# Two transformer blocks on one core: another order for the last attention head and the branch product, and post norms made tile by tile

## What was changed

The post norms: squares are summed with two additions in place of a reduction over a strided view, and the last eight tiles go straight to the matmul by ones; the root's table is loaded ahead in the second one; the first four tiles are scaled, added and split one by one (`add_first`); all low parts are made tile by tile, without the scaled copies that ScalarE made; the first group of the next projection takes its parts as they come (`by_k`). `ffn` and `rkv` write their groups to the two halves of PSUM by turns, and their norm's mean goes to bank 3. With `by_k`, a unit waits for its whole low weight part. In the second attention's last step the exponentials come earlier, the output is made before the branch's first two units, and the sigmoid of the gates is done in three pieces, the first ahead of the branch's second unit.

```diff
+            pe.wait_ge(lo_ready, 2 * u + 2)
...
-                    if k % 2 == 0:
-                        pe.wait_ge(lo_ready, 2 * u + k // 2 + 1)
...
-        by_turns = [L[n] for n in ("branch", "w_o", "ffn2")]
+        by_turns = [L[n] for n in ("ffn", "rkv", "branch", "w_o", "ffn2")]
...
             def group_part(self, g):
-                n = self.tok.stop - self.tok.start
-                nc.vector.wait_ge(group_sq, 4 * self.nth + g + 1)
-                nc.vector.tensor_reduce(self.parts[:, g, 0:n],
-                                        self.squares[:, 4 * g:4 * g + 4, 0:n].rearrange("p k t -> p t k"),
-                                        AX, ALU.add).then_inc(group_sum, 1)
+                n, v = self.tok.stop - self.tok.start, nc.vector
+                v.wait_ge(group_sq, 4 * self.nth + g + 1)
+                one, two = self.squares[:, 4 * g:4 * g + 2, 0:n], self.squares[:, 4 * g + 2:4 * g + 4, 0:n]
+                v.tensor_tensor(one, one, two, ALU.add).then_inc(group_half, 1)
+                v.wait_ge(group_half, 4 * self.nth + g + 1)
+                v.tensor_tensor(self.parts[:, g, 0:n], one[:, 0], one[:, 1], ALU.add).then_inc(group_sum, 1)
...
+            def sqrt_table(self):
+                nc.scalar.activation(half_a0[:, 0:1], lam[:, 7:8], ACT.Sqrt)
...
             def part(self, g):
...
+                v.tensor_tensor(f_part[:, g], one[:, 0], one[:, 1], ALU.add).then_inc(post_part, 1)
...
             def mean_last(self):
-                for n in range(4):
-                    nc.tensor.wait_ge(post_sq, 7 * self.q + 4 + n)
-                    mm = nc.tensor.matmul(psum[:, POST_BANK[self.q], 0:SEQ], ones[:, :], f_sq[:, 12 + n],
-                                          start=False, stop=n == 3, skip_group_check=True)
+                for k in range(8, KT):
+                    nc.tensor.wait_ge(post_sq, 7 * self.q + (3 if k < 12 else k - 8))
+                    mm = nc.tensor.matmul(psum[:, POST_BANK[self.q], 0:SEQ], ones[:, :], f_sq[:, k],
+                                          start=False, stop=k == KT - 1, skip_group_check=True)
                 mm.then_inc(post_mean, 1)
...
+            def add_first(self):
+                v = nc.vector
+                v.wait_ge(post_gain, 4 * self.q + 1)
+                for k in range(5):
+                    if k < 4:
+                        v.tensor_tensor(f_gain[:, k], f_gain[:, k], rstd[:, X], ALU.mult) \
+                            .then_inc(post_scaled, 1)
+                        v.wait_ge(post_scaled, 7 * self.q + k + 1)
+                        v.tensor_tensor(res[:, k, X], res[:, k, X], f_gain[:, k], ALU.add) \
+                            .then_inc(post_added, 1)
+                    if k > 0:
+                        part_lo(self.nxt, res[:, k - 1, self.tok], k - 1, self.tok, self.gain_next(k - 1))
...
                 v.tensor_tensor(res[:, c, X], res[:, c, X], f_gain[:, c], ALU.add) \
                     .then_inc(post_added, 1)
             def hi(self, g):
-                s = nc.scalar
-                s.wait_ge(post_added, 4 * self.q + g + 1)
                 for k in range(4 * g, 4 * g + 4):
+                    nc.scalar.wait_ge(post_added, 7 * self.q + min(k + 1, g + 4))
                     part_hi(self.nxt, res[:, k, self.tok], k, self.tok, self.gain_next(k))
-                if g > 0:
...
             def lo(self, g):
-                v = nc.vector
-                if g == 0:
-                    for k in range(4):
-                        v.wait_ge(act_hi_ready, ACT_BASE[self.nxt] + k + 1)
-                        ins = v.scalar_tensor_tensor(out=act_lo[:, k, self.tok], in0=res[:, k, self.tok],
-                                                     scalar=self.gain_next(k),
-                                                     in1=act_hi[:, k, self.tok].bitcast(F32),
-                                                     op0=ALU.mult, op1=ALU.subtract)
-                else:
...
-                    ins = v.tensor_tensor(act_lo[:, c, self.tok], by_gain[g % 3][:, :, 0:n],
-                                          act_hi[:, c, self.tok].bitcast(F32), ALU.subtract)
-                ins.then_inc(act_lo_ready, 1)
-            def act_hooks(self):
-                return {1: [lambda: self.by_gain(3)],
-                        2: [lambda: self.hi(1), lambda: self.group_square(0)],
-                        3: [lambda: self.hi(2), lambda: self.group_square(1), lambda: self.group_square(2)],
-                        4: [lambda: self.hi(3), lambda: self.group_square(3), norm_rstd(self.norm, self.tok)]}
+                for k in range(4 * g, 4 * g + 4):
+                    part_lo(self.nxt, res[:, k, self.tok], k, self.tok, self.gain_next(k))
+            def act_first(self):
+                self.square_last()
+                self.std()
+                unit_hi(L[self.nxt], 0, 1)
+                self.hi(0)
+            def act_hooks(self, rstd_at):
+                return {1: [lambda: self.by_gain(3), lambda: self.hi(1), lambda: self.group_square(0)],
+                        3: [lambda: self.hi(2), lambda: self.group_square(1)],
+                        4: [lambda: self.hi(3), lambda: self.group_square(2), lambda: self.group_square(3)],
+                        rstd_at: [norm_rstd(self.norm, self.tok)]}
             def dve_hooks(self):
-                return {0: [self.rstd, lambda: self.add(0), lambda: self.add(1), lambda: self.lo(0)],
-                        2: [lambda: self.add(2), lambda: self.lo(1), lambda: self.group_part(0)],
-                        3: [lambda: self.add(3), lambda: self.lo(2), lambda: self.group_part(1),
-                            lambda: self.group_part(2)],
-                        4: [lambda: self.lo(3), lambda: self.group_part(3),
-                            norm_inv(self.norm, self.tok)]}
+                return {0: [self.rstd, self.add_first],
+                        1: [lambda: self.add(1)],
+                        2: [lambda: self.lo(1), lambda: self.add(2)],
+                        3: [lambda: self.lo(2), lambda: self.group_part(0), lambda: self.add(3)],
+                        4: [lambda: self.lo(3)] + [lambda g=g: self.group_part(g) for g in (1, 2, 3)]}
...
                 if j == 8:
-                    side(4)
+                    side(8)
+                    unit_lo(L["branch"], 0, 0)
                     for k in range(8):
                         part_lo("branch", y_src(k), k, X)
-                        if k == 3:
-                            unit_lo(L["branch"], 0, 0)
                     side()
                     continue
                 fs, fmx = fs_s[j % 2], fmx_s[:, j % 2]
...
+            for j in range(8):
+                side(4)
                 if j > 0:
...
-                    if j == 8:
-                        side()
-                        unit_hi(L["branch"], 0, 0)
-                        for k in range(8):
-                            part_hi("branch", y_src(k), k, X)
+                    values(j - 1)
+                    side(8)
+                    if j == 7:
+                        exps(7)
+                    weights(j - 1)
+                    if j == 7:
+                        unit_hi(L["branch"], 0, 0, [0])
+                    side(3)
+                    outs(j - 1)
+                    if j == 7:
+                        unit_hi(L["branch"], 0, 0, [1])
                     else:
-                        side(8)
...
-                    if j == 8:
-                        unit_hi(L["branch"], 0, 1)
-                        for k in range(8, 15):
-                            part_hi("branch", y_src(k), k, X)
-                    else:
-                        side(3)
...
-                    if j < 8:
                         side(FOX_LAST)
                 else:
                     side(5)
-                if j < 8:
...
+                if j < 7:
+                    exps(j)
+            weights(7)
+            values(7)
+            side()
+            for k in range(8):
+                part_hi("branch", y_src(k), k, X)
+            outs(7)
+            gates_sigmoid(0)
+            unit_hi(L["branch"], 0, 1)
+            for k in range(8, KT):
+                if k == KT - 1:
+                    s.wait_ge(*fa.after(("o", 7)))
+                part_hi("branch", y_src(k), k, X)
         def fox_pe(side):
...
+                if 0 < j < 8:
+                    values(j - 1)
+                    side(3)
                 if j < 8:
...
                                       ident)
                 mm.then_inc(*fp.did(("wt", j - 1)))
                 if j == 8:
-                    branch_first(1)
+                    values(7)
+                    side(4)
+                    pe.wait_ge(*fa.after(("v", 7)))
                 else:
                     side(3)
                 pe.wait_ge(*fa.after(("wt", j - 1)))
...
-                if j < 8:
+                if j < 7:
                     side(FOX_LAST)
+            side()
```

(128 more changed lines are left out.)

67 lines of the change are left out of this document (24 added, 43 removed).

## What the kernel has to compute

```python
def first_block(x, ...):
    ...
    mix = jnp.concatenate([a, c], axis=-1) @ w_out[l]
    x = x + rms_norm(mix, norm_mix_post[l])
    hn = rms_norm(x, norm_ffn_pre[l])
    f = (jax.nn.silu(hn @ w_gate[l]) * (hn @ w_up[l])) @ w_down[l]
    x = x + rms_norm(f, norm_ffn_post[l])
    return x

def _layer(h, n1, w_in, ...):          # second block; h is 16 meta tokens, then x
    xn = _rms(h, n1)
    proj = xn @ w_in
    z_rwkv, z_fox, z_gate = jnp.split(proj, (RWKV_COLS, RWKV_COLS + FOX_COLS), axis=-1)
    ...
    y_a = _rwkv7(z_rwkv, ...)
    y_b = _fox(z_fox, q_g, k_g, f_bias)   # the second attention, 16 heads of 64
    gates = jax.nn.sigmoid(z_gate.astype(F32)).astype(h.dtype)
    g_a, g_b = jnp.split(gates, 2, axis=-1)
    merged = g_a * (y_a @ w_a) + g_b * (y_b @ w_b)
    h = h + merged @ w_o
    ...
```

## The kernel as it stood

| | |
|---|---|
| device time, median of 3 | 3034.46 us (3030.53 to 3036.22) |
| profiled execution: device time / span | 3033.01 / 3030.9 us |
| TensorE (PE) busy | 2950.7 us, 97% of the span |
| VectorE (DVE) busy | 1708.5 us, 56% |
| ScalarE (ACT) busy | 1258.6 us, 42% |
| GpSimd (POOL) busy | 53.1 us, 2% |
| mean granted TensorE clock | 0.99 |
| HBM traffic | 159 GB/s over the span |

### One profiled run, no edit

The page is one execution under the profiler, slowest core; times in us unless marked ns, Lnnn a source line. Parts: engine busy times, 40 slices in busy tenths (PEclk is TensorE's granted clock), DMA queues, the critical chain, the costliest instruction groups (busy, mean ns, idle before and its releaser), DMA issues.

```text
span 3030.9 us, 56847 instructions
## 1 busy us (share of the span) xinstructions
PE 2950.7 (97%) x24321; PEld 2842.9 (94%) x24321; DVE 1708.5 (56%) x2588; ACT 1258.6 (42%) x1874; POOL 53.1 (2%) x102
## 2 busy tenths in 40 slices
PE   8999989999999999899999999998999999999999
PEld 8999989999999998898888888887999999999999
DVE  6467665554554445755656656664665545545444
ACT  5355444333333434544333333454444333334433
POOL 1000000000000000000000000000000000000000
PEclk9999999999999999999999999998999999999999
DMA  6665445555555555455233234443555555555554
GB/s 242 196 176 156 153 140 169 191 180 184 190 180 185 189 180 167 133 180 140 73 94 84 79 86 131 119 134 104 189 187 175 186 181 187 185 181 189 185 181 138
DMA packets 370319, 485.03 MB, mean 160 GB/s; under 512 B 12360, under 2 KB 181655, under 8 KB 370151
## 3 DMA queue, kind: packets, MB, share of 16 engines
q1 hardware_dynamic: 362752, 471.55, 49.5%
q0 software_dynamic: 4112, 7.88, 0.9%
q10 hardware_dynamic: 3302, 3.39, 0.4%
HBM read 475.76 MB, written 7.01 MB: 159 GB/s over the span
## 4 chain that ended last, share of the span: by engine, by line
PE 91%; DVE 6%; ACT 2%; issue 1%; DMA 0%; SPq 0%; ACTq 0%; DVEq 0%
PE psum L371 22%; PE psum L370 22%; PE psum L369 22%; PE psum L522 6%; PE psum L526 5%; PE psum L524 5%; PE psum L1749 3%; DVE w_lo L320 2%; ACT w_hi L311 1%; PE psum L1731 0%; DVE arena L803 0%; PE psum L2511 0%; DMA w_raw<-w_in 0%; ACT w_hi L504 0%; PE psum L350 0%
## 5 line engine op out<-in xcount | busy, mean ns | idle before, releaser
L369 PE MATMUL psum<-act_hi,w_hi 128*128 128x256 f32 (+2 forms) x5776 | 1630.5, 282 | 41.8 <-DVE w_lo L320 19.6
L370 PE MATMUL psum<-act_lo,w_hi 128*128 128x256 f32 (+2 forms) x5776 | 1636.0, 283 | 0.0
L371 PE MATMUL psum<-act_hi,w_lo 128*128 128x256 f32 (+2 forms) x5776 | 1633.7, 283 | 0.0
L320 DVE TENSOR_TENSOR w_lo<-w_raw,w_hi 128x1024 fp32r<-128x1024 f32 x728 | 859.2, 1222 | 877.0 <-ACT w_hi L311 877.0
L311 ACT ACTIVATE w_hi<-w_raw 128x1024 fp32r<-128x1024 f32 x728 | 730.9, 1051 | 1181.4 <-PE psum L371 1177.5
L369 PEld LDWEIGHTS psum<-act_hi,w_hi 128*128 128x128 f32 (+1 forms) x5776 | 1097.0, 190 | 48.0 <-DVE act_lo L894 18.8
L371 PEld LDWEIGHTS psum<-act_hi,w_lo 128*128 128x128 f32 (+1 forms) x5776 | 1098.2, 190 | 0.0
L370 PEld LDWEIGHTS psum<-act_lo,w_hi 128*128 128x128 f32 (+1 forms) x5776 | 1089.6, 189 | 0.3
L522 PE MATMUL psum<-act_hi,w_hi 128*128 128x256 f32 (+1 forms) x1280 | 392.5, 307 | 0.0
L526 PE MATMUL psum<-act_hi,w_lo 128*128 128x256 f32 (+1 forms) x1280 | 363.9, 284 | 0.0
L524 PE MATMUL psum<-act_lo,w_hi 128*128 128x256 f32 (+1 forms) x1280 | 363.7, 284 | 0.0
(11 more groups left out here) (385 smaller groups left out, 1559.5 us busy)
## 6 DMA issues: line engine op xcount, KB each, us to landing
w_raw<-w_in SPq DMA_DIRECT2D x128, 1024.0 KB, 5.7
w_raw<-w_down SPq DMA_DIRECT2D x88, 1024.0 KB, 5.1
w_raw<-w_gate_up SPq DMA_DIRECT2D x88, 1024.0 KB, 5.0
w_raw<-w_gate SPq DMA_DIRECT2D x44, 1024.0 KB, 5.2
w_raw<-w_up SPq DMA_DIRECT2D x44, 1024.0 KB, 5.2
w_raw<-w_out SPq DMA_DIRECT2D x16, 1024.0 KB, 5.2
w_raw<-w_o SPq DMA_DIRECT2D x16, 1024.0 KB, 5.0
w_raw<-w_branch_a SPq DMA_DIRECT2D x8, 1024.0 KB, 5.0
```

Of the source, the lines that this page charges most:

```text
L320: nc.vector.tensor_tensor(w_lo[:, s % 2, 2 * h:2 * h + 2, 0:wd], w_raw[:, s % RAW, 2 * h:2 * h + 2, 0:wd], w_hi[:, s % 2, 2 * h:2 * h + 2, ...
L369: pe.matmul(dst, w1, x1, start=first, stop=False, skip_group_check=True)
L370: pe.matmul(dst, w1, x0, start=False, stop=False, skip_group_check=True)
L371: mm = pe.matmul(dst, w0, x1, start=False, stop=stop and k == UNIT_K - 1, skip_group_check=True)
```

## A guess before measuring

The prediction took TensorE, busy for 97% of the span, to bound the kernel. It summed 7 + 11 + 16 - 2 = 32 us of gain to a time of 3003 us, range 2990 to 3018.

## On the chip

The edit saved 1.3% of the run time.

The kernel after takes 2993.53 us (median of 4, 2993.34 to 2995.99) against 3034.62 us (3030.53 to 3036.22): 41 us less, ratio 0.9868 with a 95% interval of 0.9851 to 0.9886. The profiled execution took 2993.36 us, its span is 2991.3 us, 39.6 us less than before.

What follows compares the result with a forecast made beforehand.

Steps and rivals of the forecast that it cites:

- TensorE bounds the kernel, the change can win only where it starves: Whole kernel: TensorE is busy for 97% of the span, so gains come only at three places where it waits.
- The last head: Second attention's last head: side products fill in, the branch's third unit starts near 2081 us, not 2097.2; 16 us sooner.
- First post norm: Next projection's first product starts near 436.7 us, about 4.7 us earlier, its fifth unit near 466; together 7 us.
- Second post norm: The same 7 us, a 1.3 us table load ahead of the root, most of a 5.0 us wait: 11 us.
- Small losses: First projection's first units wait for a whole weight unit, and low parts by single tiles cost more: 2 us lost.
- The slower rival: Side products run out, TensorE idles in head 7, VectorE's queue sets norm starts: 8 us lost, 3042 us; slower 0.03.

## Afterwards

### Why the time fell by 41 us, and where the prediction was off

**The main cause** is the end of the second attention. Putting only this part into the kernel before gave 20.1 of the 41 us (3014.0 against 3034.1). Before, TensorE waited ahead of each of the branch's first three units (4.1, 4.8 and 4.5 us) until ScalarE and VectorE had made that unit's parts, which ScalarE began only behind head 7's exponentials and copies: 13.3 us of waiting in a window of 110 us with a granted clock of 0.91. That is 20 us (0.09 x 2 x 110) at 1.2 GHz, and the three units took 8.6, 8.3 and 7.9 us where the kernel after takes 5.7 for each: 7.8 us more. Together that is the 21.1 us by which the kernel after, and the one with this part alone, gain on the kernel before in the stage. With the exponentials earlier and the side products laid between the head's steps, TensorE does not wait once in the stage and stays at 2.4 GHz. Moving a piece of the sigmoid ahead is worth 0.4 us of it: with that piece put back the kernel took 2996.2 us, but most of that difference was there before the stage. The other moves in this part were not tried one by one.

The prediction, 3003 us with a range of 2990 to 3018, from a sum of 32 us, holds the time in its range, and its terms went as follows.

- *"TensorE bounds the kernel, the change can win only where it starves"*: so it was. 29.0 of 39.6 us are idle time gone. But it left out that starved stretches also run at half clock; that gave the other 10.6 us, as busy time that fell from 2950.7 to 2940.1 us.
- *The last head, 16 us*: this is the mis-sized term, 21.1 us. The forecast was that the branch's third unit would start near 2081 us instead of 2097.2, and that part of the waits for weight parts would stay. The third unit started at 2060.7 us, 36.6 earlier, of which 17.6 had been won ahead of the stage: 19.0 us, 3 more than forecast. None of the waits stayed, and the third unit itself ran in 5.7 us instead of 7.9, which the sum left out.
- *First post norm, 7 us*: 4.4 us. The first product starts at 436.7 us and the fifth unit at 465.6, both as forecast (436.7 and 466), but 1.7 us of that lead had been won ahead of the norm, so the fifth unit gained 5.7 us. The step that failed comes behind it: VectorE's queue sets the sixth unit, whose weight parts start at 470.1 us, behind the norm's reciprocal and the evacuation. TensorE waits 0.8 us for them, and the lead falls by 1.1 us.
- *The projection ahead of that norm, not in the sum*: 3.3 us. TensorE waited there for low weight parts three times, 0.9 us each, and in the kernel after for 0.3 us in all. ScalarE made four copies with the gain (1.7 us) ahead of the next unit's high weight part, and now makes them behind it. The cheaper sums are not the cause, since the kernel with the reductions put back lost nothing there. The order of the copies alone was not tried.
- *Second post norm, 11 us*: 11.8 us. The mean's wait fell from 5.0 to 0.3 us and the first product's from 9.2 to 4.5.
- *Small losses, 2 us*: 3.1 us at the sixth unit of the first projection, where the wait for a whole weight unit showed as one of 3.0 us. By the mixer's output projection it is 1.6 us, the difference having come in code that is the same. With the wait for half a unit put back, the profiled execution led by 2.9 us, but the median (2993.2 us) did not move.
- *The slower rival*, TensorE idle in head 7 and VectorE's longer queue eating the first tile's gain: TensorE is not idle there. VectorE's queue did hold up the units behind the first at both norms (waits of 0.4 to 1.4 us), but the gain survived it.

**What the post norms gain by.** Three parts were taken out of the kernel after, one at a time. With every group written to the same half of the banks the median was 8.4 us higher (9.5 us lost at the two norms in the trace), with reductions in place of additions 8.3 us (5.6 us in the trace), and with four tiles at a time in place of one 7.5 us (4.1 us). In the traces that is 19.2 us, more than the 16.2 us that the two norms gave, so they can't be added up. Of the 19.2 us TensorE is idle for 9.2; the rest is busy time at a lower clock. What else separates these kernels from the kernel after in the profiled executions arose away from the two norms, most of it in code that is the same.

**The clock.** In each of these stretches part of the time behind a long wait of TensorE was granted at 1.2 GHz only. In the last head three waits, the longest 4.8 us, made four slices of 10 us with 0.90, 0.76, 0.66 and 0.76. At the first norm the clock from 430 to 480 us is 0.90 with a wait of 8.8 us, 0.90 with one of 7.5 us (four tiles at a time), and 0.97 in the kernel after, with one of 4.5 us and smaller ones behind it. But the length of the wait alone does not fix it: the same 4.5 us went with 0.93 where TensorE waited for half a weight unit, and with 0.90 where the reductions were put back and a wait of 2.3 us followed. The Trainium skill's page "TensorE: Matmul & The Clock Gate" (section "Why this matters for your kernels") advises against idle gaps between bursts of matmuls for this reason. The traces agree: the last head's stage went from 0.91 to 1.00 when its gaps were filled.

**The sums.** VectorE's groups in the kernel before (a maximum over runs of 256 elements, and the sum of four tiles over a strided view), and the first of the two additions that replace the sum after:

```profile
L1329 DVE TENSOR_REDUCE small<-arena 128x2 f32<-128x512 f32 x8 | 5.4, 680 | 0.0
L803 DVE TENSOR_REDUCE arena<-arena 128x256 f32<-128x1024 f32 x12 | 23.5, 1972 | 0.0
...
L801 DVE TENSOR_TENSOR arena<-arena 128x512 f32<-128x512 f32 x12 | 8.2, 685 | 0.0
```

The sum of four tiles took 1.97 us as one reduction, and 0.68 and 0.42 us as two additions. The Trainium skill's page "VectorE: DVE Perf Modes" (section "The perf-mode tier table") puts reductions and additions on float32 at the same 1x rate. The trace agrees for the maximum: 512 elements per lane took 0.68 us, as long as an addition that writes 512. For the sums the measurement differs from it: 1024 elements took 1.97 us and an addition that writes 1024 took 1.22 us, 1.6 times as much. Whether the stride or the short run of four elements per result costs this, no run separates. The section "Rules for kernel authors" of the same page of the Trainium skill calls the reduction the slowest operation and advises to restructure it, and here that paid.

### What to carry to other kernels

Where TensorE is busy for 97% of the span, look for the few places in which it waits unbroken for several microseconds, and price them twice: the wait itself, and the half clock of the products around it (here 13.3 and 7.8 us). Fill such a gap with independent products that are due anyway. Breaking a wait that can't be filled into shorter ones gained 4.1 us at the two norms here, against four tiles at a time. When a norm stands between two projections, the queue of the engine that makes the operands matters as much as the first operand: shorten that queue, and let the next group write other banks, so that the norm's factor is needed a unit later.

### What the runs showed of the hardware that was not expected

- Executions with the same code up to some point differ there by steps of about 1.5 us, and the step is one of the clock. From 37 to 70 us, in the first projection, TensorE is busy for 31.2 us in the kernel after and in three kernels derived from it whose code is the same there. But the kernel after does 257 matmuls at a clock of 1.00, and the three do 244 or 245 at 0.95. They are 2.1 to 2.4 us behind at the eighth unit.
- Such steps come in both directions. The kernel with the second attention's part alone has the code of the kernel before from the second norm to the last head; it was 1.9 us ahead of it behind that norm and 1.4 us behind it ahead of the last head. So a difference of 2 or 3 us between medians of four runs can't be laid to an edit without the aligned traces.
- A wait of 4.5 us behind the norm left the clock of 50 us at 0.97, 0.93 or 0.90, depending on the kernel; one of 7.5 us left it at 0.90. With four tiles at a time, 3.5 us more of waiting in all cost 4.1 us at the two norms.
